# Up projection of a conv FFN: a third silu buffer, and the silus and phase-0 wrap at a chunk's end in another order

## What was changed

Three `sa` buffers in place of two. The left and right taps of tile 7 and of tile 0 count as done without the wrap; the wraps of both halves have semaphores of their own (`v_ea`, `v_ev`) and stand behind the next chunk's left taps. The silu of tile 7 goes from the next chunk's tile 0 to its tile 1, that of tile 0 from the next chunk's tile 0 to its tile 2.

```diff
-            sa = [at_kb("sa%d" % i, 20 + 2 * i, [128, 512], F32) for i in range(2)]
+            NSA = 3
+            sa = [at_kb("sa%d" % i, 20 + 2 * i, [128, 512], F32) for i in range(NSA)]
...
+            v_ea, v_ev = sem("end_a_done"), sem("end_v_done")
...
                     e.wait_ge(v_rv, taps_done(n))
+                    if tt == 7:
+                        e.wait_ge(v_ev, i + 1)
...
                     e.wait_ge(v_ra, taps_done(n))
-                    if k >= 2:
-                        e.wait_ge(p_ab, k - 1)
-                    e.activation(out=sa[k % 2][:], in_=buf(n, ca, c0a)[:], func=AF.Silu).then_inc(a_sa, 1)
+                    if n % 8 == 7:
+                        e.wait_ge(v_ea, n // 8 + 1)
+                    if k >= NSA:
+                        e.wait_ge(p_ab, k - NSA + 1)
+                    e.activation(out=sa[k % NSA][:], in_=buf(n, ca, c0a)[:], func=AF.Silu).then_inc(a_sa, 1)
...
-                    if tt >= 2:
+                    if tt >= 3 or (tt == 2 and i == 0):
                         silu(8 * i + tt - 2)
-                    elif tt == 0 and i >= 1:
+                    elif tt == 2:
+                        silu(8 * i - 1)
+                        silu(8 * i)
+                    elif tt == 1 and i >= 1:
                         silu(8 * i - 2)
-                        silu(8 * i - 1)
...
                     tap(c, 0, NM, col + NM, w_right)
-                    tap(c0[i % 2], 1, NM, col + NM, w_left)
+                    tap(c0[i % 2], 1, NM, col + NM, w_left).then_inc(done, 1)
+
+                def wrap(n, c, x0, w_right, kept, done):
+
+                    i = n // 8
                     e.wait_ge(kept, i + 1)
                     e.scalar_tensor_tensor(out=c[:, NM:511], in0=x0[i % 2][:, 1:NM], scalar=vcol(w_right),
                                            in1=c[:, NM:511], op0=ALU.mult, op1=ALU.add).then_inc(done, 1)
...
                     if n < NT:
                         left(n, 4, buf(n, cv, c0v), V_FW + (22 + n // 8) * 3, a_cv, v_lv)
+                    if n >= 1 and p % 8 == 7:
+                        wrap(p, buf(p, ca, c0a), x0a, wa_ + 2, a_x0a, v_ea)
+                        wrap(p, buf(p, cv, c0v), x0v, wv_ + 2, a_x0v, v_ev)
```

More of the change, by code:

```diff
@@ L1419, in s5_pool @@
                     e.wait_ge(v_rv, taps_done(n))
+                    if tt == 7:
+                        e.wait_ge(v_ev, i + 1)
                     if tt == 1 and i >= 2:
                         e.wait_ge(d_ab[b], 16 * (i // 2))
-                    e.tensor_tensor(out=ab[b][:, tt * 512:(tt + 1) * 512], in0=sa[k % 2][:], in1=buf(n, cv, c0v)[:],
+                    e.tensor_tensor(out=ab[b][:, tt * 512:(tt + 1) * 512], in0=sa[k % NSA][:], in1=buf(n, cv, c0v)[:],
                                     op=ALU.mult).then_inc(p_ab, 1)
@@ L1464, in keep @@
                     if i >= 2:
-                        e.wait_ge(used, 8 * (i - 1))
+                        e.wait_ge(used, i - 1)
                     e.activation(out=x0[i % 2][:], in_=ps[:, base * 512:base * 512 + NM], func=AF.Identity).then_inc(done, 1)
@@ L1480, in s5_act @@
                     if tt == 0:
-                        keep(n, 0, x0a, a_x0a, v_ra)
+                        keep(n, 0, x0a, a_x0a, v_ea)
                     e.activation(out=buf(n, ca, c0a)[:], in_=bank(n % RING), func=AF.Identity, bias=vcol(V_FB + i),
@@ L1486, in s5_act @@
                     if tt == 0:
-                        keep(n, 4, x0v, a_x0v, v_rv)
+                        keep(n, 4, x0v, a_x0v, v_ev)
                         if i >= 2:
@@ L1495, in s5_act @@
                                  scale=vcol(V_FW + (22 + i) * 3 + 1)).then_inc(a_cv, 1)
-                silus(NT)
+                silu(NT - 2)
+                silu(NT - 1)
             def s5_dve(e):
@@ L1527, in right, with right_end @@
                         tap(c, 0, 512, col + NM, wcol).then_inc(done, 1)
-                def right_end(n, base, c, c0, x0, w_left, w_right, kept, before, done):
+                def right_end(n, base, c, c0, w_left, w_right, before, done):
                     i = n // 8
@@ L1545, in s5_dve @@
                     elif n >= 1:
-                        right_end(p, 0, buf(p, ca, c0a), c0a, x0a, wa_, wa_ + 2, a_x0a, v_la, v_ra)
+                        right_end(p, 0, buf(p, ca, c0a), c0a, wa_, wa_ + 2, v_la, v_ra)
                     if n < NT:
@@ L1551, in s5_dve @@
                     elif n >= 1:
-                        right_end(p, 4, buf(p, cv, c0v), c0v, x0v, wv_, wv_ + 2, a_x0v, v_lv, v_rv)
+                        right_end(p, 4, buf(p, cv, c0v), c0v, wv_, wv_ + 2, v_lv, v_rv)
                     if n < NT:
                         left(n, 4, buf(n, cv, c0v), V_FW + (22 + n // 8) * 3, a_cv, v_lv)
+                    if n >= 1 and p % 8 == 7:
+                        wrap(p, buf(p, ca, c0a), x0a, wa_ + 2, a_x0a, v_ea)
+                        wrap(p, buf(p, cv, c0v), x0v, wv_ + 2, a_x0v, v_ev)
             def s5_sp(e):
```

## What the kernel has to compute

```python
D_MODEL, SEQ, D_FF, FFN_CONV_WIDTH = 1024, 4096, 2816, 3
...
    un = rms_norm(h, norm_ffn_g[l])
    up = depthwise_conv(un @ w_up[l], ffn_dw_w[l], ffn_dw_b[l])   # centred, 3 taps along the sequence
    a, val = jnp.split(up, 2, axis=-1)
    h = h + (jax.nn.silu(a) * val) @ w_down[l]
return rms_norm(h, norm_final_g)
```

## The kernel as it stood

| what | value |
|---|---|
| time, median of 3 runs | 2550.07 us |
| profiled execution: its own time / span of the slowest core | 2548.16 / 2546.6 us |
| spans of the 8 cores | 2538.3 to 2546.6 us |
| TensorE matmul busy | 2414.5 us (95%) |
| VectorE busy | 1379.6 us (54%) |
| ScalarE busy | 1049.6 us (41%) |
| GpSimd busy | 701.0 us (28%) |
| up-projection matmuls (`wua`, `wuv`), 1408 each | 332.6 and 332.3 us busy, 379 ns each |
| idle before the `wuv` matmuls, released by the taps of `cv` | 9.0 of 20.7 us |
| VectorE taps of `cv`, x352 | 218.2 us busy, 125.4 us idle before, released by ScalarE's centre of `cv` |
| ScalarE silu out of `ca`, x154 | 97.1 us busy, 291.6 us idle before, 169.5 of it released by VectorE's taps of `ca` |
| GpSimd product, x154 | 195.8 us busy, 407.1 us idle before |

### Its profile

How to read it: one execution, slowest core, us unless ns; L and a number is a source line. 1 busy time by engine, 2 the same in 40 slices (tenths; PEclk the granted TensorE clock), 3 DMA queues, 4 the chain that set the end, 5 groups by cost and what they waited for, 6 DMA issues and landing times.

```text
span 2546.6 us, 39476 instructions; the slowest of 8 cores (2538.3 to 2546.6 us)
## 1 busy us (share of the span) xinstructions
PE 2414.5 (95%) x12678; PEld 1143.1 (45%) x12678; DVE 1379.6 (54%) x2099; ACT 1049.6 (41%) x1647; POOL 701.0 (28%) x726
## 2 busy tenths in 40 slices
PE   6999999799999989898999998999999999999998
PEld 3544445344444545454444444444444444444443
DVE  4541111467734666666734445777777777732222
ACT  2212333355543565656642222555555555521111
POOL 4422344322202030303143332334333333300000
PEclk9999999999999999999999999999999999999999
DMA  8743663412212212121356544133322122264652
GB/s 200 197 119 91 141 144 97 120 63 67 67 38 54 51 42 51 42 51 42 76 147 178 163 139 127 38 80 76 74 67 59 50 67 54 72 189 152 194 193 99
DMA packets 180375, 252.82 MB, mean 99 GB/s; under 512 B 57040, under 2 KB 137040, under 8 KB 175952
## 3 DMA queue, kind: packets, MB, share of 16 engines
q1 hardware_dynamic: 161936, 208.35, 27.0%
q0 software_dynamic: 18240, 41.95, 10.2%
HBM read 196.79 MB, written 95.42 MB: 115 GB/s over the span
## 4 chain that ended last, share of the span: by engine, by line
PE 45%; ACT 8%; issue 7%; DVE 6%; POOL 2%; ACTq 0%; DVEq 0%; POOLq 0%
PE ps L37 40%; ACT cv L1494 4%; PE ps L960 3%; DVE cv L1501 3%; DVE ca L1501 2%; ACT ca L1482 2%; POOL ab L1422 2%; PE ps L943 1%; POOL at L872 1%; PE ps L127 1%; ACT c0v L1494 0%; PE ps L938 0%; ACT rl L1019 0%; ACT pT L1037 0%; DVE c0a L1501 0%
## 5 line engine op out<-in xcount | busy, mean ns | idle before, releaser
L37 PE MATMUL ps<-t_uT,wuv 128*128 128x512 bf16 x1408 | 332.3, 379 | 20.7 <-DVE cv L1501 9.0
L37 PE MATMUL ps<-t_uT,wua 128*128 128x512 bf16 x1408 | 332.6, 379 | 0.7 <-DVE hT L1310 0.7
L1422 POOL TENSOR_TENSOR ab<-sa,cv 128x512 bf16<-128x512 f32 x154 | 195.8, 1271 | 407.1 <-DVE cv L1501 360.8
L37 PE MATMUL ps<-wd,actt 128*128 128x512 bf16 x1280 | 288.4, 381 | 3.3 <-DVE ca L1501 3.3
L1501 DVE SCALAR_TENSOR_TENSOR cv<-ps,t_vecs,cv 128x512 f32<-128x512 f32 (+1 forms) x352 | 218.2, 661 | 125.4 <-ACT cv L1494 125.4
L37 PEld LDWEIGHTS ps<-t_uT,wuv 128*128 128x128 bf16 x1408 | 129.8, 97 | 210.2 <-issue 71.0
L1459 ACT ACTIVATE sa<-ca 128x512 f32<-128x512 f32 x154 | 97.1, 630 | 291.6 <-DVE ca L1501 169.5
L1501 DVE SCALAR_TENSOR_TENSOR ca<-ps,t_vecs,ca 128x512 f32<-128x512 f32 (+1 forms) x352 | 217.0, 658 | 0.3 <-ACT ca L1482 0.3
L37 PEld LDWEIGHTS ps<-t_uT,wua 128*128 128x128 bf16 x1408 | 137.4, 98 | 166.8 <-issue 5.8
L37 PEld LDWEIGHTS ps<-wd,actt 128*128 128x128 bf16 x1280 | 125.6, 98 | 155.8 <-issue 6.0
L37 PE MATMUL ps<-t_wv,t_uT 128*128 128x512 bf16 x768 | 178.1, 388 | 15.0 <-DVE t_vt L629 8.9
(11 more groups left out here) (152 smaller groups left out, 3575.5 us busy)
## 6 DMA issues: line engine op xcount, KB each, us to landing
act_scr<-ab SPq DMA_DIRECT2D x20, 1024.0 KB, 4.4
t_xt<-x SPq DMA_DIRECT2D x32, 512.0 KB, 6.0
xt<-x SPq DMA_DIRECT2D x32, 512.0 KB, 4.7
h_scr<-hT SPq DMA_DIRECT2D x32, 512.0 KB, 5.2
ht<-h_scr SPq DMA_DIRECT2D x32, 512.0 KB, 3.7
out<-ot SPq DMA_DIRECT2D x32, 512.0 KB, 2.6
v_scr<-t_vt SPq DMA_DIRECT2D x96, 128.0 KB
vb<-v_scr SPq DMA_DIRECT2D x12, 1024.0 KB, 6.8
```

The source lines that it names most:

```text
L37: ins = e.matmul(out, lhsT=l, rhs=m, start=(i == 0), stop=(i == n - 1))
L1422: e.tensor_tensor(out=ab[b][:, tt * 512:(tt + 1) * 512], in0=sa[k % 2][:], in1=buf(n, cv, c0v)[:], op=ALU.mult).then_inc(p_ab, 1)
```

## Timing with the edit

The edit saved 0.98% of the run time.

The changed kernel takes 2524.01 us (median of 6 runs); the kernel before took 2549.95 us in the same comparison. The ratio is 0.9902, 95% interval [0.9891, 0.9914]: 1% faster, 25.9 us. Two of the six executions of each kernel fell in the chip's slower state (2645.05 us and more); over the other four the medians are 2547.66 and 2521.97 us, 25.7 us apart.

A forecast was written before the change was run, and what follows sets the result against it. The prediction took the ScalarE-VectorE loop in the up projection as the bound. Saving 1.2 us at each of 21 chunk ends gives 25 us, all else unchanged: 2525 us, range 2518 to 2537.

The forecast's parts named there:

- The bound: Up projection: a ScalarE-VectorE loop sets the pace, 29.47 us a chunk, not TensorE, busy 96.36 of 100 us.
- The size: Chunk ends: next chunk's first silu at 8.0 us, not 9.2; 1.2 us less per chunk, 25 us over 21.
- TensorE's own pace: Up projection: 128 undisturbed matmuls want about 27.6 us a chunk, below the 28.3 us forecast after the change.
- The third buffer: Middle tiles: the silu waits for the taps, not a buffer, so a third silu buffer alone gives nothing.
- The risk named: Chunk ends: centre of `cv` of tile 1 one silu-to-taps step later; 31 us lost against 25 gained, 2556 us.
- the part given to the wraps: Chunk ends: wraps moved behind the next chunk's left taps, at 3.7 and 4.1 us, fill time in which VectorE idled.
- the layout: Chunk end's new order with the profile's durations, from the `cv` taps at 1883.36 to the next chunk's first silu, 8.0 us.

## Afterwards

### Why the prediction was right, and where one step of it was not

**The main cause.** Before, ScalarE stood before the silu of a chunk's last tile until VectorE had added the wrap, and everything ScalarE had to do next (the copy of phase 0 of the value half, that half's centre of tile 0, the centre of `ca` of tile 1) stood behind it in program order. VectorE ran out of work and idled twice per chunk, 16.5 us for the centre of `c0v` and 5.8 us for the centre of `ca` of tile 1 in all 21 ends. After the change 0.5 us of this is left. Moving only the two silus behind those centres, with two silu buffers and the wraps in their old place, took the kernel from 2548.74 to 2521.71 us (ratio 0.9897), as much as the whole change did (2549.95 to 2524.01, ratio 0.9902). The order of ScalarE's silus is the whole of the gain, within the noise.

**The bound.** The prediction said that TensorE, though 96% busy, didn't set the pace, but a loop of ScalarE and VectorE did: right taps of `ca`, silu, centre of `cv`, taps of `cv`. This held: between the chunk ends VectorE waited 132 times for the centre of `cv`, 125.4 us before and 125.8 after. Cutting 1.2 us a chunk from that loop at the chunk's end cut 1.2 us a chunk from the time, and TensorE's busy share rose from 481.62 to 496.92 of 500 us without any change to its own work.

**The size.** The prediction laid the chunk's end out instruction by instruction, from the last full taps of `cv`. It put the silu of tile 7 at 4.3 us, the first taps that wait for the centre of `cv` of tile 1 (the right taps of `c0v`; the first taps into `cv` itself follow at 6.4) at 5.8 and the next chunk's first silu at 8.0, in place of 9.2 before. The trace after shows 4.29, 5.78 and 7.98, and a chunk takes 28.25 us in place of 29.47. The forecast was 25 us for 21 chunk ends; the traces show 24.2 us for the 20 ends between the first and the last phase-0 copy and 1.1 us for the last end, 25.3 us. The medians are 25.9 us apart.

**TensorE's own pace** was put at 27.6 us a chunk, so that the loop at 28.3 would still be the longer one. In the trace before, eight matmuls start 1.73 us after the eight before them where nothing holds them up, 0.216 us each, and 128 of them take 27.6 us:

```profile
1862.90 1.89 PE L37 MATMUL ps<-t_uT,wuv 128*128 128x512 bf16 x8
...
1864.63 1.89 PE L37 MATMUL ps<-t_uT,wua 128*128 128x512 bf16 x8
```

The Trainium skill, page "VectorE: DVE Perf Modes", section on the TRN2 errata for operations that read SBUF, gives 215 ns for a matmul of 512 columns; the trace agrees. The kernel that leaves out the wraps, and with them a part of the result, reached that pace: 27.60 us a chunk on average over the 20 chunks after the first, with TensorE busy in 100.00 of 100 us.

**The third buffer** was expected to give nothing, since the silus in mid-chunk wait for VectorE's taps. With that buffer alone the kernel took 2549.85 us against 2548.74, ratio 1.0007. In the trace many of these silus are put down to GpSimd, because its product happened to end just then:

```profile
1876.89 1.27 POOL L1422 TENSOR_TENSOR ab<-sa,cv 128x512 bf16<-128x512 f32 x1 [2.54 <-DVE cv L1501]
...
1880.57 1.27 POOL L1422 TENSOR_TENSOR ab<-sa,cv 128x512 bf16<-128x512 f32 x1 [2.41 <-DVE cv L1501]
1881.00 1.40 DVE L1501 SCALAR_TENSOR_TENSOR ca<-ps,t_vecs,ca 128x512 f32<-128x512 f32 x2
...
1881.89 0.63 ACT L1459 ACTIVATE sa<-ca 128x512 f32<-128x512 f32 x1 [1.72 <-POOL ab L1422]
```

The silu at 1881.89 started 0.05 us after a product ended (1880.57 + 1.27 = 1881.84), but also 0.15 us after the first of two taps of `ca` (1881.00 + 0.74 = 1881.74), and 0.15 us is the step by which the other silus out of `ca` in this chunk follow their taps. Nor is the named product the one whose buffer this silu takes: with two buffers that is the product before it, which had ended at 1876.89 + 1.27 = 1878.16. The label stayed when the third buffer was there (85.4 us in 49 waits).

**The risk named**, that the centre of `cv` of tile 1, now behind a silu that waits for the wrap, would be handed over one step later and turn the gain into a loss (2556 us), did not occur: that centre started 4.83 us after the last full taps, and VectorE did not wait for it. The mechanism is real in a small size. With the silu of tile 0 put right behind that of tile 7, the centre slips by 0.52 us, VectorE idles 0.42 us, and the kernel takes 2532.48 us: 10.5 us more than the changed kernel's 2521.97.

**The step that was wrong** is the part given to the wraps. The prediction said that the wraps, moved behind the next chunk's left taps, fill time in which VectorE idled. Once ScalarE is out of the way, VectorE works back to back for the whole boundary, with the wraps in either place: the right taps of `c0v` come 5.78 us after the last full taps both times. Nor are the wraps free there: without them the kernel took 2506.06 us, 15.9 us less than the changed kernel's 2521.97. The total came out all the same, because the layout counted all of VectorE's taps and wraps, whatever their order.

### What to carry to other kernels

When two engines hand each other work, look at what stands behind a wait in the waiting engine's program order: here one silu that needed a late result held back two centres that did not need it. Moving it by one tile, and the silu behind it by two, was worth 1% of the whole kernel; with both moved by one tile, and the wraps moved as well, it was 0.6% (2532.48 us). A sum over one period of the loop, instruction by instruction with the durations of the trace, forecast this change to about 1 us; include every instruction of the fuller engine, since here their order did not matter while their number did. Before adding a buffer, test whether the releaser that a trace names is the true one: compare the step from each candidate's end to the start with the step where there is only one candidate, and look in the program for which result the instruction waits.

### What the runs showed of the hardware

Two of ScalarE's reads of PSUM took 24 ns longer in the new order. The copy of phase 0 of the value half has a median of 365 ns before and 389 ns after, and the centre of `c0v` 770 and 794 ns; the work is the same, and what differs is that VectorE's taps of 512 columns, which read PSUM too, now run beside them. The lines are of the views by tile, before:

```profile
L1466 ACT ACTIVATE x0v<-ps x22: 363/365/384, 1587.9 to 2211.5; 128x256 f32<-128x256 f32 x22
...
L1494 ACT ACTIVATE c0v<-ps,t_vecs x22: 769/770/772, 1588.2 to 2211.8; 128x512 f32<-128x512 f32 x22
```

and after (duration in ns: least, median, most; first and last start in us):

```profile
L1472 ACT ACTIVATE x0v<-ps x22: 384/389/393, 1589.0 to 2185.3; 128x256 f32<-128x256 f32 x22
...
L1502 ACT ACTIVATE c0v<-ps,t_vecs x22: 772/794/799, 1589.3 to 2185.6; 128x512 f32<-128x512 f32 x22
```

That VectorE's work in PSUM is the reason was not tested, and one line speaks against so simple a rule: the centre of `c0a` starts together with VectorE's `cv` taps in both kernels (1883.36 before, 1873.65 after) and has a median of 777 ns in both. In the changed kernel the 24 ns are off the path that sets the time, since VectorE works back to back there.
